# Strassen-Winograd products for 16 gate weight units of the second block's two feed-forward networks

### Which function is being tuned?

```python
def rms_norm_2(x, g):
    y = xf * lax.rsqrt(jnp.mean(xf * xf, axis=-1, keepdims=True) + EPS)
    return y * g

def swiglu(x, w_in, w_out):
    gate, up = jnp.split(x @ w_in, 2, axis=-1)
    return (jax.nn.silu(gate) * up) @ w_out

def second_block(x, p, ...):
    h = x
    h = h + 0.5 * swiglu(rms_norm_2(h, ffn1_norm), ffn1_w_in, ffn1_w_out)
    h = h + hybrid_mixer(rms_norm_2(h, mix_norm), ...)
    h = h + 0.5 * swiglu(rms_norm_2(h, ffn2_norm), ffn2_w_in, ffn2_w_out)
    ...
```

### What does the change do?

In pairs 3 to 10 of both FFNs (16 gate units) the gate's product is computed as a 2x2 block product in the Strassen-Winograd form. The weight unit is cut in two halves of rows and two of columns, the tokens into two halves of rows and two of 256 tokens. Seven block products of 4 tiles, three passes and 256 tokens take the place of 48 matmuls of 512 tokens. VectorE forms four weight sums for each such unit (ssum, in the place of wlo[0]) and three of their low parts; ScalarE rounds the three plain quarters that are used (sxh) and the sums; GpSimd makes the low parts of the plain quarters and of the fourth sum. VectorE adds the parts of the result from PSUM. For this the tokens are normalised before pair 2: VectorE writes xn, and x2hi and x2lo are written again during the value unit of pair 1 and the gate unit of pair 2; four token sums (tsum, thi, tlo) are made once in each FFN. The products of gate and value stay in one buffer (hid) and are split in high and low parts only as the down stage begins.

The diff, cut to its core (new semaphores share registers with older ones by a table, not shown):

```diff
+SEVEN_FROM = 3
...
+def seven_units(w):
+
+    units = pairs_up(w)
+    for i in range(2 * SEVEN_FROM, FC, 2):
+        v = units[i].reshape(P, KC, 2, P)
+        quarters = [v[:, 0:4, 0], v[:, 4:8, 0], v[:, 4:8, 1], v[:, 0:4, 1]]
+        units[i] = np.ascontiguousarray(np.concatenate(quarters, axis=1)).reshape(1, P, UT * P)
+    return units
+
...
-    units += pairs_up(v["ffn1_w_in_2"][0]) + down_units(v["ffn1_w_out_2"][0])
+    units += seven_units(v["ffn1_w_in_2"][0]) + down_units(v["ffn1_w_out_2"][0])
...
 
         hhi = at("hhi", [P, FC, SEQ], F32R, offset=arena)
         hlo = at("hlo", [P, FC, SEQ], F32R, offset=arena + 4 * FC * SEQ)
+        hid = at("hid", [P, FC, SEQ], offset=arena + 4 * FC * SEQ)
+        xn = at("xn", [P, KC, SEQ], offset=arena)
+        thi = at("thi", [P, 4, 4, HALF], F32R, offset=arena)
+        tsum = at("tsum", [P, 4, 4, HALF], offset=arena + 16384)
+        tlo = at("tlo", [P, 4, 4, HALF], F32R, offset=arena + 16384)
+        sxh = at("sxh", [P, 3 * BANK], F32R, offset=arena + 32768)
+        sxl = at("sxl", [P, 3 * BANK], F32R, offset=arena + 38912)
+        wsum = at("wsum", [P, HALF], offset=temp + 8224)
+        vsum = at("vsum", [P, 2, HALF], offset=temp + 8224 + 4 * HALF)
+        psum1 = at("psum1", [P, HALF], offset=temp + 8224 + 12 * HALF)
         cg = at("cg", [P, 2, SEQ], offset=temp)
         gact = at("gact", [P, 2, SEQ], offset=temp + 4096)
+        cgf, gactf = (t[:].rearrange("p a n -> p (a n)") for t in (cg, gact))
         cvl = at("cvl", [P, 2, SEQ], offset=temp + 8224)
         up = at("up", [P, 2, TN], offset=temp + 4096)
         fold1 = at("fold1", [P, TN], offset=temp + 12672)
...
+            def low_sevens(unit0, layer):
+
+                first = unit0 // 2 + SEVEN_FROM
+                with pool.Fori(first, first + SEVENS) as i:
+                    pool.wait_ge(sig("a_hi"), i + (since("a_hi", layer) + 1 - first))
+                    for q in range(3):
+                        cols = slice(q * BANK, (q + 1) * BANK)
+                        nc.gpsimd.tensor_tensor(sxl[:, cols], raw[0][:, cols], sxh[:, cols].bitcast(F32), ALU.subtract)
+                    pool.wait_ge(sig("hi_done"), i * 2 + 1)
+                    cols = slice(3 * BANK, 4 * BANK)
+                    nc.gpsimd.tensor_tensor(wlo[0][:, cols], ssum[:, cols], whi[0][:, cols].bitcast(F32), ALU.subtract
+                                            ).then_inc(sig("lo_done"), 1)
+                    pool.wait_ge(sig("hi_done"), i * 2 + 2)
+                    for q in range(3):
+                        low_part(1, q)
+                    low_part(1, 3).then_inc(sig("lo_done"), 1)
...
-                act.wait_ge(sig("gate_ready"), done + 1)
+                ready = FC // 2 + 10 * (layer - 1)
+
+                def plain_hi(i):
+
+                    b = unit0 % 2
+                    act.wait_ge(sig("raw_ready0"), (i + (unit0 // 2 + 1)) * 16)
+                    act.wait_ge(sig("unit_done"), i * 2 + (unit0 + 1))
+                    nc.scalar.copy(sxh[:], raw[b][:, 0:3 * BANK]).then_inc(sig("a_hi"), 1)
+
+                def sums_hi(i):
+
+                    act.wait_ge(sig("s_sum"), i * 4 + (since("s_sum", layer) - 4 * SEVEN_FROM + 8))
+                    nc.scalar.copy(whi[0][:], ssum[:]).then_inc(sig("hi_done"), 1)
+
+                def silu_first(i):
+
+                    act.wait_ge(sig("prod"), i + done)
+                    nc.scalar.activation(gactf[:, 0:HALF], bank(0)[:, 0:HALF], ACT.Silu)
+
+                def silu_rest(i):
+
+                    act.wait_ge(sig("gate_ready"), i + ready)
+                    nc.scalar.activation(gactf[:, HALF:], cgf[:, HALF:], ACT.Silu).then_inc(sig("gate_act"), 1)
+
+                def hidden_high(i):
+
+                    act.wait_ge(sig("prod"), done + i + 1)
+                    nc.scalar.copy(hhi[:, 2 * i:2 * i + 2, :], hid[:, 2 * i:2 * i + 2, :]).then_inc(sig("hid_hi"), 1)
+
+                act.wait_ge(sig("gate_ready"), ready + 1)
                 silu(0)
+                hi_of(unit0 + 4)
+                for k in range(KC):
+                    act.wait_ge(sig("xn_ready"), since("xn_ready", layer) + k + 1)
+                    if k < KC - 1:
+                        act.wait_ge(sig("chunk_free"), since("chunk_free", layer) + k + 1)
+                    else:
+                        act.wait_ge(sig("unit_done"), unit0 + 4)
+                    nc.scalar.copy(x2hi[:, k, :], xn[:, k, :]).then_inc(sig("xn_hi"), 1)
+                hi_of(unit0 + 5)
+                act.wait_ge(sig("gate_ready"), ready + 2)
                 act.wait_ge(sig("prod"), done + 1)
-                nc.scalar.copy(hhi[:, 0:2, :], cvl[:]).then_inc(sig("hid_hi"), 1)
-                with act.Fori(1, FC // 2) as i:
-                    hidden_act(i, False, unit0, done, silu)
-                    hidden_hi(i, unit0, done)
+                silu(1)
+                act.wait_ge(sig("t_sum"), since("t_sum", layer) + 4)
+                for t in range(4):
+                    nc.scalar.copy(thi[:, t], tsum[:, t]).then_inc(sig("t_hi"), 1)
+                plain_hi(2)
+                act.wait_ge(sig("prod"), done + 2)
+                nc.scalar.activation(gact[:], pair(bank(0, 2)), ACT.Silu).then_inc(sig("gate_act"), 1)
+                sums_hi(2)
+                hi_of(unit0 + 7)
+                with act.Fori(SEVEN_FROM, FC // 2 - 1) as i:
+                    plain_hi(i)
+                    silu_first(i)
+                    sums_hi(i)
+                    silu_rest(i)
+                    weights_hi(1, i + (unit0 // 2 + 1))
+                hi_of(unit0 + FC)
+                silu_first(FC // 2 - 1)
+                silu_rest(FC // 2 - 1)
+                for i in range(5):
+                    hidden_high(i)
+                hi_of(unit0 + FC + 1)
+                for i in range(5, FC // 2):
+                    hidden_high(i)
                 for u in range(unit0 + FC, unit0 + FC + FC // 2 - 1):
...
 
-            def swiglu(unit0, layer, after_down):
-                done = layer * (FC // 2)
-
-                def one(i, first):
-                    gate, value = (2, 3) if first else (unit0 % 2, 1 - unit0 % 2)
+            def swiglu(unit0, layer, gain, after_down):
+                done, vals = layer * (FC // 2), FC // 2 + 2 * (layer - 1)
+                add = vec.tensor_tensor
+
+                def folded_gate(i):
+
+                    dve.wait_ge(sig("unit_done"), 2 * i + unit0 + 1)
+                    if i:
+                        dve.wait_ge(sig("gate_act"), i + done)
+                    by_fold(cg[:], bank(0 if i else 4, 2)).then_inc(sig("gate_ready"), 1)
+
+                def folded_value(i):
+
+                    dve.wait_ge(sig("unit_done"), 2 * i + unit0 + 2)
+                    dve.wait_ge(sig("prod"), i + done)
+                    by_fold(cvl[:], bank(2 if i else 6, 2)).then_inc(sig("val_ready"), 1)
+
+                def folded_product(i):
+
+                    dve.wait_ge(sig("val_ready"), vals + i + 1)
+                    dve.wait_ge(sig("gate_act"), i + (done + 1))
+                    vec.tensor_tensor(hid[:, 2 * i:2 * i + 2, :], cvl[:], gact[:], ALU.mult).then_inc(sig("prod"), 1)
+
+                def product(i):
+
+                    dve.wait_ge(sig("unit_done"), i * 2 + (unit0 + 2))
+                    dve.wait_ge(sig("gate_act"), i + (done + 1))
+                    vec.tensor_tensor(hid[:, bass.ds(i * 2, 2), :], pair(bank(2, 2)), gact[:], ALU.mult
+                                      ).then_inc(sig("prod"), 1)
+
...
+                def t_low(t):
+
+                    dve.wait_ge(sig("t_hi"), since("t_hi", layer) + t + 1)
+                    vec.tensor_tensor(tlo[:, t], tsum[:, t], thi[:, t].bitcast(F32), ALU.subtract
+                                      ).then_inc(sig("t_lo"), 1)
+
+                def weight_sums(i):
+
+                    a11, a12, a22, a21 = [raw[0][:, q * BANK:(q + 1) * BANK] for q in range(4)]
+                    s1, s2, s3, s4 = [ssum[:, q * BANK:(q + 1) * BANK] for q in range(4)]
+                    summed = since("s_sum", layer) - 4 * SEVEN_FROM + 4
+                    dve.wait_ge(sig("raw_ready0"), (i + (unit0 // 2 + 1)) * 16)
                     dve.wait_ge(sig("unit_done"), i * 2 + (unit0 + 1))
-                    if not first:
-                        dve.wait_ge(sig("gate_act"), i + done)
-                    by_fold(cg[:], bank(2 * gate, 2)).then_inc(sig("gate_ready"), 1)
-                    dve.wait_ge(sig("unit_done"), i * 2 + (unit0 + 2))
-                    dve.wait_ge(sig("hid_lo"), i + done)
-                    by_fold(cvl[:], bank(2 * value, 2)).then_inc(sig("val_ready"), 1)
-                    dve.wait_ge(sig("val_ready"), i + (done + 1))
-                    dve.wait_ge(sig("gate_act"), i + (done + 1))
-                    vec.tensor_tensor(cvl[:], cvl[:], gact[:], ALU.mult).then_inc(sig("prod"), 1)
-                    dve.wait_ge(sig("prod"), i + (done + 1))
```

(221 more changed lines are left out.)

### Where does the old version spend its time?

How to read it: one execution, slowest core, us unless ns; L and a number is a source line. 1 busy time by engine, 2 the same in 40 slices (tenths; PEclk the granted TensorE clock), 3 DMA queues, 4 the chain that set the end, 5 groups by cost and what they waited for, 6 DMA issues and landing times.

```text
span 2153.9 us, 31464 instructions
## 1 busy us (share of the span) xinstructions
PE 2144.9 (100%) x12580; PEld 1853.2 (86%) x12580; DVE 982.3 (46%) x1478; ACT 754.6 (35%) x1022; POOL 947.4 (44%) x735
## 2 busy tenths in 40 slices
PE   9999999999999999999999999999999999999999
PEld 8897999999999887888888788888788888888888
DVE  5244454279888208322200719661876442222017
ACT  4133455342222216322212415651346332222134
POOL 3322223446555544455544541054432555555444
PEclk9999999999999999999999999999999999999999
DMA  4321111212222323222222221123220222222222
GB/s 167 104 77 62 60 59 60 99 62 96 97 97 95 107 94 122 100 97 97 97 98 98 98 99 69 40 79 137 79 79 21 98 98 97 97 97 98 98 98 98
DMA packets 31950, 195.19 MB, mean 91 GB/s; under 512 B 3968, under 2 KB 4480, under 8 KB 10096
## 3 DMA queue, kind: packets, MB, share of 16 engines
q1 hardware_dynamic: 26784, 182.86, 23.6%
q10 hardware_dynamic: 5072, 11.00, 1.6%
HBM read 189.48 MB, written 4.23 MB: 90 GB/s over the span
## 4 chain that ended last, share of the span: by engine, by line
PE 90%; DVE 3%; POOL 2%; issue 2%; ACT 1%; DMA 1%; SPq 0%; POOLq 0%; DVEq 0%; ACTq 0%
PE ps L2597 76%; POOL wlo L743 2%; PE ps L3247 2%; PE ps L2665 2%; PE ps L3462 1%; PE ps L3446 1%; PE ps L3382 1%; PE ps L3329 1%; DMA raw<-wstream 1%; PE ps L2913 1%; PE ps L2840 1%; PE ps L2875 0%; PE ps L2936 0%; PE ps L3427 0%; PE ps L2972 0%
## 5 line engine op out<-in xcount | busy, mean ns | idle before, releaser
L743 POOL TENSOR_TENSOR wlo<-raw,whi 128x512 fp32r<-128x512 f32 (+2 forms) x724 | 942.0, 1333 | 1176.2 <-ACT whi L839 1089.6
L839 ACT CAST whi<-raw 128x2048 fp32r<-128x2048 f32 x160 | 305.7, 1911 | 816.5 <-PE ps L2597 759.5
L2597 PE MATMUL ps<-x2hi,whi 128*128 128x512 f32 (+1 forms) x1152 | 451.7, 392 | 0.4 <-DVE x2lo L1631 0.4
L2597 PE MATMUL ps<-x2hi,wlo 128*128 128x512 f32 (+1 forms) x1152 | 445.2, 386 | 0.0
L2597 PE MATMUL ps<-x2lo,whi 128*128 128x512 f32 (+1 forms) x1152 | 444.9, 386 | 0.0
L2597 PE MATMUL ps<-xhi,whi 128*128 128x256 f32 (+2 forms) x1304 | 263.2, 283 | 0.6 <-DVE vb L1746 0.3
L2597 PE MATMUL ps<-xlo,whi 128*128 128x256 f32 (+2 forms) x1304 | 260.7, 281 | 0.0
L2597 PE MATMUL ps<-xhi,wlo 128*128 128x256 f32 (+2 forms) x1304 | 260.7, 281 | 0.0
L2597 PEld LDWEIGHTS ps<-x2hi,whi 128*128 128x128 f32 x1152 | 216.5, 188 | 47.3 <-issue 3.8
L2597 PEld LDWEIGHTS ps<-x2lo,whi 128*128 128x128 f32 x1152 | 216.5, 188 | 44.2 <-issue 1.9
L2597 PEld LDWEIGHTS ps<-x2hi,wlo 128*128 128x128 f32 x1152 | 216.4, 188 | 43.9
(11 more groups left out here) (509 smaller groups left out, 2804.1 us busy)
## 6 DMA issues: line engine op xcount, KB each, us to landing
raw<-wstream SPq DMA_DIRECT2D x170, 1024.0 KB, 4.8
ncb<-c_rows ACTq DMA_DIRECT2D x8, 256.0 KB, 3.6
ple_rows<-ple_out ACTq DMA_DIRECT2D x4, 512.0 KB, 3.5
bias<-bias_rows ACTq DMA_DIRECT2D x8, 256.0 KB, 4.3
ple<-ple_rows ACTq DMA_DIRECT2D x4, 512.0 KB, 5.5
out_dram<-outb SPq DMA_DIRECT2D x8, 256.0 KB, 2.5
h_all<-h SPq DMA_DIRECT2D x1, 792.0 KB, 10.5
h_all<-h SPq DMA_DIRECT2D x2, 264.0 KB, 7.3
```

The costliest lines, as they stand in the source:

```text
L743: return nc.gpsimd.tensor_tensor(wlo[b][:, cols], raw[b][:, cols], whi[b][:, cols].bitcast(F32), ALU.subtract)
L839: nc.scalar.copy(whi[b][:], raw[b][:]).then_inc(sig("hi_done"), 1)
L2597: ins = mm(dst, w[slot][:, cols], xx(tok), start=first and p_ == 0, stop=last and p_ == 2, skip_group_check=True)
```

### What were the times without the change?

| what | value |
|---|---|
| device time, median of 3 runs | 2156.07 us |
| device time of the profiled execution | 2155.7 us |
| its span | 2153.9 us |
| TensorE (PE) busy | 2144.9 us, 100% of the span |
| VectorE (DVE) busy | 982.3 us, 46% |
| ScalarE (ACT) busy | 754.6 us, 35% |
| GpSimd (POOL) busy | 947.4 us, 44% |
| share of TensorE in the chain that ended last | 90% |
| granted TensorE clock | 1.0 |

### Did it help?

About level: a run takes 0.28% more time than it did.

The changed kernel takes 2162.26 us (median of 12 runs, 2161.06 to 2163.39) against 2155.76 us for the kernel before (12 runs): a ratio of 1.0028, 95% interval 1.002 to 1.0036. It is 6.5 us slower. The profiled execution took 2162.28 us, with a span of 2160.5 us.

What follows compares the result with a forecast made beforehand. TensorE was taken to bound the time in both FFNs. The sum was 2156.1 - 12.8 saved + 10.4 charged for waits = 2153.7 us; predicted 2153 us, range 2143 to 2164 us.

Steps and rivals of the forecast that it cites:

- The place where TensorE would wait: Before the first changed gate unit of each FFN, where VectorE's preparation fits less well under pair 2's matmuls; charged 4.5 us each.
- The way to a slower time that the prediction named: In the loop, sums come a microsecond late in each of 14 passes, for about 2167 us; slower overall had chance 0.24.
- The saving: Changed gate units: 84 matmuls at 120 ns take 10.08 us, not 10.88, saving 0.80 us each, 12.8 us for 16.
- The loop: Next gate unit's sums must be ready within one value unit, 10.88 us; estimated some 10.2 us, charged about nothing.
- the charge of 4.5 us for each FFN: Before the first changed unit: TensorE's wait while VectorE's preparation list outlasts pair 2's 21.8 us of matmuls.
- The first estimate: VectorE's preparation list from the start of pair 2's gate unit, ScalarE's roundings in between: about 22.4 us alone.
- the second: The same VectorE preparation list, beside GpSimd: about 28 us against 21.8 us of matmuls in pair 2.
- The wait at pair 2's gate unit: Tokens normalised only after the norm is known must be there at pair 2's gate unit; charged 0.7 us for each FFN.

### Why the prediction of a small gain was wrong

The prediction was 2153 us, 3 us faster (its own sum gives 2153.7); the measured change was 6.5 us slower. The place where TensorE would wait was named, but the price of that wait was too low, and the price of the clock behind it was missing. The way to a slower time that the prediction named, sums that come too late in every pass of the loop, was not the one that came.

- The saving was right. It was put at 0.80 us for a changed unit, because a matmul of 256 tokens steps at 120 ns and not at half of the 226.7 ns of 512. Measured: 10.07 us for 84 matmuls, 0.78 us saved for a pair, 12.5 us in all against 12.8 us predicted. TensorE is indeed busy for 7.5 us less.
- The loop was right. The next unit's sums were to be ready some 10.2 us into a value unit of 10.88 us; in a pass of FFN1 they were ready after 8.9 us (the changed unit ended at 982.78 us, the last low part, below, at 991.68), and no pass showed a wait.

```profile
988.39 3.29 DVE L2319 TENSOR_TENSOR wlo<-ssum,whi 128x512 fp32r<-128x512 f32 x3 [1.98 <-ACT whi L1325]
```

- The step that failed is the charge of 4.5 us for each FFN for the preparation of the first changed unit. It lay between what about 22.4 us for VectorE's list alone and about 28 us beside GpSimd would leave uncovered by pair 2's 21.8 us of matmuls. The first estimate was right: with GpSimd quiet the list took 22.6 us in FFN1, from the first low part of the tokens to the last of the weight sums. Beside GpSimd it took 30.5 us in FFN1 and 31.2 us in FFN2, so the second was some 3 us too low, and nothing spoke for a value between the two: GpSimd is at work during the greater part of the list: in FFN1 the eight low parts of the tokens, the last two of the token sums and the three of the weight sums, 18.9 us of it as measured, ran largely beside it. The list began 0.8 and 3.9 us before pair 2; from the start of pair 2 it took 29.7 us in FFN1 and 27.3 us in FFN2, against 21.8 us of matmuls, and TensorE waited 7.9 and 5.5 us: 13.3 us in place of 9.
- Missing in the sum was what a wait costs afterwards. TensorE's granted clock fell from 1.00 to 0.50 in the wait, and the next unit took 11.93 and 12.19 us in place of 10.07: 4.0 us more. With 56 otherwise useless matmuls in the two waits these units took 10.07 and 10.33 us, and the kernel 2159.57 us.
- The wait at pair 2's gate unit was put at 1.4 us for both FFNs and was 1.2 us, in FFN1 alone.

The sum with measured terms: 12.5 us saved, 13.3 + 4.0 + 1.2 = 18.5 us given back, 6.0 us slower, where the spans differ by 6.6 us; the other 0.6 us stays open.

The main cause of the slower time is therefore the contention of VectorE and GpSimd while the first changed unit of each FFN is prepared. Shown by taking it away: with GpSimd's low parts in that stretch cut to 32 of 512 columns, or left out, and VectorE's and ScalarE's work kept, VectorE's same list ended 3.0 us before TensorE needed it, wait and slow unit were gone in both FFNs, and the kernel took 2144.76 us, 17.5 us less than the changed kernel. That the gain of the seven products is real was shown from the other side: with the first changed pair moved from pair 3 to pair 4, so that the preparation, still beside GpSimd, has 43.6 us of matmuls to hide behind, the kernel took 2147.81 us, 8 us less than before the change.

### What carries over to other kernels?

A change that moves work from the limiting engine into others can pay in the steady loop and be billed at its entry, as this one: add up the list of each helping engine for the first pass, at the speed that it has beside its neighbours, and compare it with the matmuls that cover it. Where two estimates of a stretch differ by whether two engines collide, look at who works when, rather than take the middle. Here waits of 7.9 and 5.5 us on TensorE also made the work behind them 1.9 and 2.1 us longer, so price such a wait at more than its length, or begin the new scheme one stage later.

### What did the runs show of the hardware that was not expected?

VectorE and GpSimd fell into step when both read two operands from SBUF: beside each other, VectorE's subtractions of 512 columns and GpSimd's both took 1.7 us (0.6 to 0.7 and 1.3 us alone), and with 1024 columns on VectorE both took about 2.3 us (1.2 and 1.3 us alone). A pair takes nearly as long as the two in a row, and the shorter operation pays most: VectorE's 512 columns took more than 2.5 times as long.

In the runs with added matmuls and with the first changed pair moved, GpSimd seems to have paused for some 3.6 us among its four low parts of pair 2's value unit in FFN1 (issue, in the chain; in the timeline the first of the four lasts 3.83 us), which cost TensorE 0.8 us:

```profile
879.03 0.07 POOL wlo L780
...
879.24 3.58 issue
882.82 6.76 POOL wlo L780 x3
```

These lines are the chain of the run with the added matmuls (start us, length us, what); in the changed kernel the same four operations took 6.51 us without a pause. What it is was not tried.
